# Modulation, first norm and low-rank projection as one stage that goes by channel tiles

**Trace summary.** The page is one execution under the profiler, slowest core; times in us unless marked ns, Lnnn a source line. Parts: engine busy times, 40 slices in busy tenths (PEclk is TensorE's granted clock), DMA queues, the critical chain, the costliest instruction groups (busy, mean ns, idle before and its releaser), DMA issues. The chain is left out here.

```text
span 2832.8 us, 61401 instructions; the slowest of 8 cores (2805.3 to 2832.8 us)
## 1 busy us (share of the span) xinstructions
PE 2408.1 (85%) x27622; PEld 2027.5 (72%) x27622; DVE 1360.6 (48%) x2428; ACT 605.0 (21%) x1036; POOL 398.9 (14%) x369
## 2 busy tenths in 40 slices
PE   5228999999985799999999985999697859999997
PEld 2118999999984588888888885999697834444443
DVE  6751677787732465456546552100111764444443
ACT  0031121212232444445444420000100100000001
POOL 0000000000000323323323320000000022322321
PEclk9669899999897899999999996999898979999998
DMA  9612666666654110011011003677676549999995
GB/s 316 215 56 78 241 243 248 240 243 237 215 181 137 41 46 28 22 46 44 7 44 46 5 8 139 232 257 278 213 261 228 192 161 341 338 337 339 338 341 190
DMA packets 105589, 507.95 MB, mean 179 GB/s; under 512 B 21104, under 2 KB 30576, under 8 KB 57456
## 3 DMA queue, kind: packets, MB, share of 16 engines
q1 hardware_dynamic: 74800, 317.76, 33.0%
q0 software_dynamic: 23040, 167.78, 17.3%
q10 hardware_dynamic: 7488, 18.48, 1.7%
HBM read 482.49 MB, written 21.50 MB: 178 GB/s over the span
## 5 line engine op out<-in xcount | busy, mean ns | idle before, releaser
L130 PE MATMUL kvr_ps<-h_hi,kvr_w_hi 128*128 128x320 f32 (+1 forms) x1280 | 317.3, 314 | 30.3 <-DVE kvr_w_lo L119 30.2
L2048 DVE CUSTOM_DVE_ANT_0 e_prod<-e_u,e_h_ps 128x1024 f32<-128x1024 f32 x160 | 195.5, 1222 | 279.5 <-DMA e_u<-in_u_tab,e_ids 265.3
L130 PE MATMUL kvr_ps<-h_lo,kvr_w_hi 128*128 128x320 f32 (+1 forms) x1280 | 315.1, 312 | 0.0
L130 PE MATMUL kvr_ps<-h_hi,kvr_w_lo 128*128 128x320 f32 (+1 forms) x1280 | 315.0, 312 | 0.0
L142 DVE CUSTOM_DVE_ANT_0 kvr_prod<-kvr_ada,cond_rows 128x2048 f32<-128x2048 f32 x128 | 292.9, 2289 | 2.2
L1979 PE MATMUL e_o_ps<-e_v,e_act 128*80 128x512 f32 x640 | 288.5, 594 | 0.2 <-DVE e_act L2039 0.2
L130 PEld LDWEIGHTS kvr_ps<-h_hi,kvr_w_hi 128*128 128x128 f32 x1280 | 232.2, 199 | 34.5 <-DVE kvr_w_lo L119 17.6
L130 PEld LDWEIGHTS kvr_ps<-h_lo,kvr_w_hi 128*128 128x128 f32 x1280 | 232.7, 200 | 0.0
L130 PEld LDWEIGHTS kvr_ps<-h_hi,kvr_w_lo 128*128 128x128 f32 x1280 | 232.4, 199 | 0.0
L1108 POOL TENSOR_TENSOR r_m_l<-r_m,r_masks 128x768 f32<-128x768 f32 x80 | 156.2, 1956 | 427.3 <-PE r_bank L707 202.7
L119 DVE TENSOR_TENSOR kvr_w_lo<-kvr_w_raw,kvr_w_hi 128x1024 fp32r<-128x1024 f32 x96 | 117.5, 1224 | 202.0 <-ACT kvr_w_hi L115 202.0
(11 more groups left out here) (335 smaller groups left out, 3992.1 us busy)
## 6 DMA issues: line engine op xcount, KB each, us to landing
own_w<-in_w_own SPq DMA_DIRECT2D x114, 1024.0 KB, 5.4
kvr_ada<-in_w_ada_rows SPq DMA_DIRECT2D x64, 1024.0 KB, 6.6
kvr_w_raw<-in_w_kvr SPq DMA_DIRECT2D x96, 512.0 KB, 7.2
m_rows<-in_w_ada_rows SPq DMA_DIRECT2D x20, 1024.0 KB, 18.6
s_kv<-kvr_out ACTq DMA_DIRECT2D x32, 416.0 KB, 2.6
r_kv<-s_kv SPq DMA_DIRECT2D x32, 416.0 KB, 4.1
m_ada<-in_w_ada_early SPq DMA_DIRECT2D x12, 1024.0 KB, 20.7
x_in<-in_x SPq DMA_DIRECT2D x16, 320.0 KB, 8.0
```

The source lines that it names most:

```text
L130: last = pe.matmul(out[:, bank, 0:t1 - t0], w, x[:, slot * UK + k, t0:t1], start=(slot == 0 and k == 0 and n == 0), stop=(slot == 1 and k ...
L2048: dve.tensor_tensor_reduce(prod[:], u[:, t % SLOTS, half * HALF_D:(half + 1) * HALF_D], h_ps[:, half, :], 1.0, 0.0, ALU.mult, ALU.add, sco ...
```

**Timings so far.**

| what | value |
|---|---|
| median of 3 runs | 2826.48 us |
| profiled execution, its own time | 2834.62 us |
| profiled execution, span of the slowest core (core 7) | 2832.8 us |
| spans of the 8 cores | 2805.3 to 2832.8 us |
| mean granted clock of the dies (1 is full) | 0.927 and 0.919 |
| TensorE busy, share of the span | 2408.1 us, 85% |
| VectorE busy | 1360.6 us, 48% |
| ScalarE busy | 605.0 us, 21% |
| GpSimd busy | 398.9 us, 14% |

**Reference program.**

```python
mod = jax.nn.silu(c) @ w_ada + b_ada              # (2048) @ (2048, 6*2048), for c and for c_ctx
sh1, sc1, gt1, sh2, sc2, gt2 = jnp.split(mod, 6, axis=-1)
h = _rmsnorm(x, norm1_g) * (1 + sc1) + sh1
(u_b, u_c, u_x, r, k, v, wd_f, wd_b, ad_f, ad_b, gd, gate_a, gate_b) = jnp.split(h @ w_in, cuts, axis=-1)
# wd_f, wd_b (both through tanh later), ad_f, ad_b: four low-rank outputs of 96 columns each
```

**Modification.** The three phases become one, `front`. One list (`ORDER`) gives the order of its loads: `r` is a row of the modulation for VectorE, `p` a quarter chunk of it for TensorE, `x` four channel tiles of x, `w` the low-rank weights of two channel tiles. Waits between the engines go by channel tile: a tile of h is made when its own scale and shift are there, and its low-rank products follow. The scaling by the root and both subtractions that make low parts go to GpSimd, the scale and shift to ScalarE. The four outputs of 96 columns are packed into three tiles of 128; their copies and stores stand at the end, and the unused rows of the outputs in HBM are stored as zeros. h_lo takes the memory of x. The removed functions are those shown above; the new one, cut:

```diff
+def front(nc, io, mod, cond_rows, x, h_hi, h_lo):
+
+    CHUNK, PARTS, PART_SLOTS, ROW_SLOTS, W_SLOTS = 512, 4, 3, 3, 2
+    TILES, KP = CHUNK // P, KT // 4
+    N_CHUNKS, N_ROWS, N_W = MOD_PE // TILES, MOD_EARLY - MOD_PE, KT // 2
+    N_LOW, LOW_TILES = 4, 4 * LORA // P
+    LOW_FUNCS = (((0, P, ACT.Tanh),), ((0, 64, ACT.Tanh), (64, 64, ACT.Copy)), ((0, P, ACT.Copy),))
+    LOW_STORES = (2, 0)
+    LOW_PLACES = ((0, 0, 96, 0, 0), (0, 96, 32, 1, 0), (1, 0, 64, 1, 32), (1, 64, 64, 2, 0), (2, 0, 32, 2, 64), (2, 32, 96, 3, 0))
+    ROWS = [*range(KT, KT + MOD_PE), *(m for k in range(MOD_PE, KT) for m in (k, KT + k))]
+    CHUNK_AT = {5: 0, 10: 1, 14: 2}
+    ORDER = ("r0 p0 x0 p1 r1 x1 p2 x2 r2 p3 x3 r3 w0 r4 p4 r5 w1 r6 p5 r7 p6 r8 p7 r9 w2 r10 p8 r11 p9 w3 r12 p10 r13 p11 w4 "
+             "r14 r15 w5 r16 r17 w6 r18 r19 w7").split()
...
+        ada, rows = sb("ada", PART_SLOTS, KP * CHUNK), sb("rows", ROW_SLOTS, D)
+        cond, sig, padded, ident, ones = sb("cond", KT, 2), sb("sig", KT, 2), sb("padded", KT, P), sb("ident", P), sb("ones", P)
+        bias, sums, prod = sb("bias", 6 * KT), sb("sums", CHUNK), sb("prod", D)
+        g, gb, amp, eps = sb("gain", KT), sb("gb", KT), sb("amp", KT, 2), sb("eps", 3)
+        sq, rstd, h = sb("sq", 2, NT), sb("rstd", NT), sb("h", 2, NT)
+        w_raw, w_hi, w_lo = sb("w_raw", W_SLOTS, N_LOW, 2 * P), sb("w_hi", W_SLOTS, 2, N_LOW * LORA, dt=F32R), sb("w_lo", W_SLOTS, 2, N_LOW * LORA, dt=F32R)
+        low_out, zeros = sb("low_out", 2, NV), sb("zeros", NV)
+        raw_of = lambda u: w_raw[:, u % W_SLOTS].rearrange("p n (j m) -> p n j m", j=2)[:, :, :, 0:LORA]
+        packed = lambda w, u: w[:, u % W_SLOTS].rearrange("p j (n m) -> p n j m", m=LORA)
+        sig_rows = rows[:, 1:3, :]
+
+        low_ps = ctx.enter_context(nc.psum_tensor("fr_low_ps", [P, 6, 512], F32))
+        mod_ps = ctx.enter_context(nc.psum_tensor("fr_mod_ps", [P, CHUNK], F32))
+        turned_ps = ctx.enter_context(nc.psum_tensor("fr_turned_ps", [P, CHUNK], F32))
...
         @block.sync
         def _(sync):
+            for dst, src in ((cond, "c_pair"), (cond_rows, "c_rows"), (bias, "b_ada"), (ident, "ident"), (g, "norm1_g"),
+                             (ones, "ones"), (eps, "eps")):
                 sync.dma_start(dst[:], io[src]).then_inc(small_loaded, 16)
+            by_pair = io["w_lora"].rearrange("(n s) p (k m) -> s k p n m", s=2, m=2 * P)
+            for item in ORDER:
+                kind, n = item[0], int(item[1:])
+                if kind == "p":
+                    if n >= PART_SLOTS:
+                        sync.wait_ge(part_done, n - PART_SLOTS + 1)
+                    sync.dma_start(ada[:, n % PART_SLOTS, :], io["w_ada_early"][n]).then_inc(part_loaded[n % PART_SLOTS], 16)
+                if kind == "r":
+                    if n == 1:
+                        sync.wait_ge(cond_done, 2)
+                    if n >= ROW_SLOTS:
+                        sync.wait_ge(tile_done, 2 * (n - ROW_SLOTS + 1))
+                    sync.dma_start(rows[:, n % ROW_SLOTS, :], io["w_ada_rows"][ROWS[n] - MOD_PE]).then_inc(row_loaded[n % ROW_SLOTS], 16)
+                if kind == "x":
+                    for k in range(4 * n, 4 * n + 4):
+                        sync.dma_start(x[:, k, :], io["x"][k]).then_inc(x_loaded[n], 16)
+                if kind == "w":
+                    if n >= W_SLOTS:
+                        sync.wait_ge(w_lo_done, n - W_SLOTS + 1)
+                    sync.dma_start(w_raw[:, n % W_SLOTS], by_pair[n // 4, n % 4]).then_inc(w_loaded[n % W_SLOTS], 16)
+
+        @block.tensor
+        def _(pe):
+            def part(n):
+
+                c, s = divmod(n, PARTS)
+                if s == 0 and c:
+                    pe.wait_ge(copied, c)
+                pe.wait_ge(part_loaded[n % PART_SLOTS], 16 * (n // PART_SLOTS + 1))
+                for k in range(KP):
+                    last = pe.matmul(mod_ps[:], padded[:, KP * s + k, :], ada[:, n % PART_SLOTS, k * CHUNK:(k + 1) * CHUNK],
+                                     start=(s == 0 and k == 0), stop=(s == PARTS - 1 and k == KP - 1))
+                last.then_inc(part_done, 1)
+
+            def turn(c):
+
+                pe.wait_ge(copied, c + 1)
+                for m in range(TILES):
+                    at = 2 * (TILES * c + m)
+                    last = pe.matmul(turned_ps[:, at:at + 2], sums[:, m * P:(m + 1) * P], ident[:, 0:2], start=True, stop=True)
+                last.then_inc(turned, 1)
+
+            def square_sum(k):
+                pe.wait_ge(squared, k + 1)
+                for a in range(2):
+                    last = pe.matmul(low_ps[:, a, 0:HALF], ones[:], sq[:, k % 2, a * HALF:(a + 1) * HALF], start=(k == 0), stop=(k == KT - 1))
+                last.then_inc(summed, 1)
+
+            def low(k):
+
+                u, j = divmod(k, 2)
+                if k == 0:
+                    pe.wait_ge(rooted, 1)
+                if j == 0:
+                    pe.wait_ge(w_lo_done, u + 1)
+                pe.wait_ge(lo_done, k + 1)
+                for t in range(LOW_TILES):
+                    wh, wl = (w[:, u % W_SLOTS, j, t * P:(t + 1) * P] for w in (w_hi, w_lo))
+                    for n, (w, v) in enumerate(((wh, h_hi), (wh, h_lo), (wl, h_hi))):
+                        for a in range(2):
+                            last = pe.matmul(low_ps[:, 2 * t + a, 0:HALF], w, v[:, k, a * HALF:(a + 1) * HALF],
+                                             start=(k == 0 and n == 0), stop=(k == KT - 1 and n == 2))
+                last.then_inc(used, 1)
+
+            pe.wait_ge(cond_done, 1)
+            pe.wait_ge(small_loaded, 16 * SMALL)
+            for n in range(4):
+                part(n)
+                for k in range(4 * n, 4 * n + 4):
+                    square_sum(k)
+            turn(0)
+            for c in range(1, N_CHUNKS):
+                for s in range(PARTS):
+                    part(PARTS * c + s)
+                    low(PARTS * (c - 1) + s)
+                turn(c)
+            for k in range(PARTS * (N_CHUNKS - 1), KT):
+                low(k)
 
         @block.scalar
         def _(act):
+            act.wait_ge(small_loaded, 16 * SMALL)
             act.activation(sig[:], cond[:], ACT.Sigmoid).then_inc(sig_done, 1)
+            act.activation(sig_rows, cond_rows[:], ACT.Sigmoid).then_inc(sig_done, 1)
+
+            def copy_chunk(c):
+                act.wait_ge(part_done, PARTS * (c + 1))
+                if c:
+                    act.wait_ge(turned, c)
+                act.activation(sums[:], mod_ps[:], ACT.Copy).then_inc(copied, 1)
+
+            def split_weights(u):
+                act.wait_ge(w_loaded[u % W_SLOTS], 16 * (u // W_SLOTS + 1))
+                if u >= W_SLOTS:
+                    act.wait_ge(used, 2 * (u - W_SLOTS + 1))
+                act.activation(packed(w_hi, u), raw_of(u), ACT.Copy).then_inc(w_hi_done, 1)
+
+            def modulate(k):
+                act.wait_ge(scaled, k + 1)
+                act.wait_ge(amp_done, k + 1)
+                act.wait_ge(*((chunk_added, k // TILES + 1) if k < MOD_PE else (shift_done, k - MOD_PE + 1)))
+                if k >= 2:
+                    act.wait_ge(lo_done, k - 1)
+                for col, t0, t1 in GROUPS:
+                    last = act.activation(h[:, k % 2, t0:t1], x[:, k, t0:t1], ACT.Identity, scale=amp[:, k, col:col + 1],
+                                          bias=mod[:, k, col:col + 1])
+                last.then_inc(affine, 1)
+                act.wait_ge(affine, k + 1)
+                act.activation(h_hi[:, k, :], h[:, k % 2, :], ACT.Copy).then_inc(hi_done, 1)
+
             for k in range(KT):
                 act.wait_ge(x_loaded[k // 4], 16 * 4)
                 if k >= 2:
                     act.wait_ge(summed, k - 1)
                 act.activation(sq[:, k % 2, :], x[:, k, :], ACT.Square).then_inc(squared, 1)
             act.wait_ge(summed, KT)
+            act.activation(halves(rstd[:]), low_ps[:, 0:2, 0:HALF], ACT.Sqrt, scale=1.0 / D, bias=eps[:, 0:1]).then_inc(rooted, 1)
+            copy_chunk(0)
             for k in range(KT):
+                if k in (0, 1):
+                    split_weights(k)
+                elif k % 2 == 0:
+                    split_weights(k // 2 + 1) if k // 2 + 1 < N_W else None
+                if k in (4, 8):
+                    copy_chunk(k // 4)
+                modulate(k)
+            act.wait_ge(used, KT)
+            act.wait_ge(zeroed, 2)
+            for n in range(N_LOW):
+                act.dma_start(io["lora"][n, LORA:P], zeros[LORA:P]).then_inc(rest_stored, 16)
+            for t in range(LOW_TILES):
+                if t >= 2:
+                    act.wait_ge(low_stored[t % 2], 16 * LOW_STORES[t % 2])
+                for p0, n, func in LOW_FUNCS[t]:
+                    out, src = low_out[p0:p0 + n, t % 2], low_ps[p0:p0 + n, 2 * t:2 * t + 2, 0:HALF]
+                    act.activation(halves(out[:, 0:NT]), src, func)
```

(153 more changed lines are left out.)

**Effect.** The edit saved 1.3% of the run time.

| | kernel before | changed kernel |
|---|---|---|
| median | 2823.51 us | 2783.95 us |
| ratio | 1 | 0.9866, 95% interval 0.9841 to 0.989 |
| first load of the next stage, median of the 8 cores | 279.0 us | 239.5 us |
| GpSimd busy | 398.9 us | 502.6 us |

The kernel is 1.3% faster: 40 us where 98 were forecast. Before's first median was 2826.48 us; with one more run beside the changed kernel it is 2823.51. In some executions one die runs at a lower granted clock and takes longer; the ratios are taken without these, a median can include one. The next stage's first load comes 39.5 us earlier, which is the whole gain of 39.6 us by the medians: the later stages neither paid nor gained.

What follows compares the result with a forecast made beforehand. VectorE's row chain sets the stage's end: 152 us, plus 12 for GpSimd and TensorE, plus 18 for the tail, near 182 instead of 280.5 us. So 2826 - 98 = 2728 us, 2702 to 2768 in 8 of 10 cases.

Steps and rivals of the forecast that it cites:

- The modulation, the norm and the projection can share their time: Stages up to 280.5 us: x and low-rank weights travel among the modulation rows; next stage's first load near 182 us.
- GpSimd has 68 us of work in 40 pieces: Fused stage, GpSimd: at 1.96 us for 768 columns, some 68 us; 16 scalings must finish before its first split.
- VectorE's row chain: Fused stage: starts near 21.6 us, 100 us for 20 rows, some 30 us lost to root and chunks; 152 us.
- 12 us are added: Fused stage: 12 us for GpSimd's 16 scalings before its first split and for TensorE's 320 ns a product.
- The last products, copies and stores take 18 us: End of the fused stage: last tile's products and serial output copies and stores, no longer hidden, take another 18 us.
- The way to a time near before's: Fused stage: GpSimd and VectorE slow each other, stage ends near 240 us, kernel 2786 us; within 2% given 0.10.

**Why the prediction was wrong.**

The forecast was 2728 us by a stage that ends at 182 us instead of 280.5; it ended at 242.1 on the slowest core (239.5 in the median of the cores) and the kernel took 2784 us. The main cause is that GpSimd's and VectorE's two-operand instructions took turns instead of running side by side, so the work that the change moved to GpSimd was paid on both engines: GpSimd's 40 operations took 103.8 us instead of 68, and VectorE's rows 7.1 us instead of 5. The order of the queues made it worse, since other engines and the loads stood waiting behind the slowed work. That the engines take turns is shown twice: 40 subtractions added to GpSimd in the kernel before, which nothing waited for, stretched VectorE's products beside them from 2.29 to 3.41 us and made that kernel 1.0% slower; and with two reorderings of the queues in place (scalings between the splits of h, splits of weights behind the tiles), moving all of GpSimd's work back to VectorE, 33 us more for it, ended the stage at 199.4 instead of 214.6 us.

- *The modulation, the norm and the projection can share their time.* Right. Loads of x leave at 6 us instead of 133, the stage ends 39.5 us earlier and the whole gain lies there; the direction was right.
- *GpSimd has 68 us of work in 40 pieces, from 1.96 us for 768 columns.* This step failed: it took 103.8 us. The price was GpSimd's undisturbed, and even a little high, because the group in the scan that it was read from holds two shapes (ns, least/median/most):

```profile
L1108 POOL TENSOR_TENSOR r_m_l<-r_m,r_masks x80: 1812/1962/2104, 954.1 to 1669.1; 128x768 f32<-128x768 f32 x40, 128x896 f32<-128x896 f32 x40
```

  The 40 of 768 columns take 1.82 us in the mean, and so did the changed kernel's splits of 768 columns where VectorE idled (1.80 to 1.82). What was missing is the other engine: beside a row product of 2.29 us an operation of 1.53 us took 3.58, and one product with one operation came every 3.54 us (141.6 us for 40): nearly the 2.29 + 1.53 = 3.82 us that they need one after the other.
- *VectorE's row chain, at 5 us a row and with some 30 us lost to the norm's root and to the chunks of the modulation that TensorE sums, ends at 152 us.* Failed: its last row product ended at 211.8 us. A row took 7.1 us beside GpSimd: products made 106.6 us instead of 91.7, and the 16 operations of two columns 16.7 us instead of the 3.5 they take with GpSimd idle. And VectorE idled 33.4 us for loads of rows and 27.7 us for the chunks. 13.6 of the 33.4 us come from GpSimd as well: from 87.2 to 115.9 us the load queue stood still, since its next load waited for GpSimd's first split of weights, behind the scalings.
- *12 us are added for GpSimd's scalings ahead of the first split and for TensorE's pace.* Too small. The scalings took 48.6 us, so the first low-rank product came at 117.5 us, and each pair of tiles drained TensorE before the next pair's weights were split. Spreading the scalings between the splits brought that product to 83.9 us and the stage's end 19.6 us forward; queueing the weights behind the tiles brought 13.1 us; both together only 24.9 us, because then the lockstep of the two engines, 7.2 us for a row and two GpSimd operations, set the end.
- *The last products, copies and stores take 18 us.* About right: 21.5 us from the last low part of h (220.6 us) to the next stage's first load, 13.5 of them behind the last product (228.6).
- *The way to a time near before's: the two engines slow each other, GpSimd's 68 us doubles and stands serially behind the root, and the stage ends near 240 us at 2786 us.* The time came almost to the number, and the cause it names is the main one, though no row that it stood on showed the two engines pressing on each other. That the number fits is in part luck: GpSimd's work grew by half and did not double, and it did not stand serially, since GpSimd idled 51.5 of the 155 us from its first scaling to its last split; the rest came from VectorE's slowed rows and the drained pairs, which this way did not price.

Of the 57.5 us between the forecast end and the measured one (239.5 - 182), both reorderings with all of GpSimd's work on VectorE recovered 40: 24.9 by the orders, then 15.2 by the engine. Most of the remaining 17 us is probably the work that the forecast had counted as free: with everything on VectorE it is busy 27.75 of the 28 us from 62 to 90 and 25.72 of the next 26, so little of the 33 us can hide there; no run tested this. How the 40 us divide between order and engine depends on which is mended first, so neither share is fixed: the scalings alone, moved back to VectorE in the old order, brought 18.7 us. All of GpSimd's work moved back in the old order was not tried.

The Trainium skill, "SBUF — State Buffer", section "SBUF: two separate sides", says that VectorE and GpSimd share one port pair as a lock held for a whole instruction, also against a VectorE operation with two inputs there. The runs agree: one product and one subtraction came every 3.54 us, 0.28 us under the sum of their times alone. "Perfetto Trace Analysis" of the Trainium skill, section "Optimizing Scalar/DVE Operations", warns that offloading between these two engines might not help; here undoing it, with both reorderings in place, gained 15.2 us at the stage's end.

**What to carry to other kernels.**

Before you move elementwise work from a busy VectorE to GpSimd, look what VectorE will run beside it: in these runs its operations of two on-chip inputs took turns with GpSimd's (fp32, products of 128x2048 beside operations of 128x640), so add the two durations instead of overlapping them, and take a price only from a stretch where both engines press. In a single list of loads, check what each load waits for: one that waits for a late split holds back every load behind it. In a fused stage, read which engine's order holds an independent tile back: a split that waits for the last tile's products, queued ahead of the next tile's work, drains the pipeline. Do not add up what single reorderings gain while two engines share a resource (19.6 and 13.1 us gave 24.9).

**What the runs showed of the hardware that was not expected.**

GpSimd's busy time includes its wait for VectorE: the same subtraction of 128x640 reads 1.53 us beside an idle VectorE and 3.58 us beside row products, so GpSimd read as full over 37 us of the changed kernel (79 to 116 us) with 15 operations, which would need some 24 us beside an idle VectorE (15 at 1.53 to 1.8 us). Small operations pay as well: one of two columns took 1.36 us instead of 0.22 when a GpSimd operation was under way. And VectorE is faster at this work by itself: 0.82 us for a tile on which GpSimd needs 1.53 alone.
